# Reordering the mixer projections, the head preparation and the release of ring slots in a two-block Trainium2 kernel

**Trace summary.** One profiled execution on the slowest core, in us unless ns is written; L12 is line 12 of the kernel. 1 busy time (PEld: TensorE's weight loads), 2 busy tenths in 40 slices (PEclk: granted clock), 3 DMA queues, 4 the chain that ended last, 5 costly groups with the idle time before them and its releaser, 6 DMA issues. The chain is left out here.

```text
span 4094.1 us, 50797 instructions
## 1 busy us (share of the span) xinstructions
PE 3665.5 (90%) x21926; PEld 2344.3 (57%) x21926; DVE 1937.7 (47%) x2570; ACT 841.1 (21%) x1198; POOL 113.2 (3%) x96
## 2 busy tenths in 40 slices
PE   7999999899999999997969955699997739999996
PEld 3444478445777666766854423499996714444442
DVE  4334434424667777765444976655665360000001
ACT  2000000212444444432020124312211200000001
POOL 0000000000000000000000001100110000000000
PEclk9999999999999999998989976699998869999998
DMA  3011120210000000002030003410101417788785
GB/s 135 31 52 41 47 87 0 100 39 31 32 32 32 16 32 32 32 21 103 1 119 31 31 6 87 171 41 22 41 22 72 197 71 280 295 314 325 293 316 215
DMA packets 72916, 393.62 MB, mean 96 GB/s; under 512 B 5392, under 2 KB 35344, under 8 KB 54160
## 3 DMA queue, kind: packets, MB, share of 16 engines
q1 hardware_dynamic: 68112, 373.91, 23.5%
q0 software_dynamic: 4608, 16.78, 1.6%
HBM read 344.00 MB, written 46.66 MB: 95 GB/s over the span
## 5 line engine op out<-in xcount | busy, mean ns | idle before, releaser
L1212 PE MATMUL ps<-sb_ht,sb_ring 128*128 128x512 f32 x1024 | 444.5, 592 | 3.4 <-PEq L154 3.1
L2870 PE MATMUL ps<-sb_zt,sb_scr 128*128 128x512 f32 x1024 | 442.3, 592 | 1.1 <-ACT sb_scr L2934 1.1
L516 PE MATMUL ps<-sb_scr 128*128 128x256 f32 (+1 forms) x1248 | 408.6, 483 | 0.0
L2870 PEld LDWEIGHTS ps<-sb_zt,sb_scr 128*128 128x128 f32 x1024 | 194.5, 190 | 245.8 <-issue 244.4
L1212 PEld LDWEIGHTS ps<-sb_ht,sb_ring 128*128 128x128 f32 x1024 | 193.3, 190 | 241.6 <-issue 241.6
L516 PEld LDWEIGHTS ps<-sb_scr 128*128 128x128 f32 x1248 | 237.0, 190 | 162.2 <-issue 143.0
L516 PE MATMUL ps<-sb_ht,sb_scr 128*128 128x512 f32 (+1 forms) x736 | 273.6, 518 | 0.0
L516 PE MATMUL ps<-sb_ht,sb_ring 128*128 128x512 f32 x544 | 250.0, 605 | 16.6 <-PEq L154 16.6
L2870 PE MATMUL ps<-sb_ring,sb_scr 128*128 128x512 f32 x512 | 227.4, 597 | 9.8 <-DMA sb_ring<-in_expert_gate 7.4
L1315 PEld LDWEIGHTS ps<-sb_ring,sb_ht 128*128 128x128 f32 x2048 | 231.2, 192 | 7.7 <-issue 7.7
L2960 DVE TENSOR_SCALAR sb_scr<-ps,sb_par 128x1024 f32<-128x1024 f32 x16 | 20.5, 1284 | 450.6 <-PE ps L2870 450.6
(11 more groups left out here) (434 smaller groups left out, 5666.3 us busy)
## 6 DMA issues: line engine op xcount, KB each, us to landing
sb_ring<-in_expert_gate SPq DMA_DIRECT2D x32, 2048.0 KB, 14.4
sb_zt<-in_expert_up SPq DMA_DIRECT2D x32, 2048.0 KB, 18.1
sb_zt<-in_expert_down SPq DMA_DIRECT2D x32, 2048.0 KB, 7.5
sb_ring<-in_hgrn_heads SPq DMA_DIRECT2D x16, 1536.0 KB, 6.8
sb_ring<-in_pool_in SPq DMA_DIRECT2D x8, 2048.0 KB, 8.1
sb_zt<-rwkv_operands SPq DMA_DIRECT2D x16, 768.0 KB, 5.7
sb_ring<-in_mix_in SPq DMA_DIRECT2D x5, 2048.0 KB, 8.7
sb_scr<-in_x SPq DMA_DIRECT2D x16, 512.0 KB, 7.5
```

Source lines behind the costliest of these rows:

```text
L516: last = nc.tensor.matmul(out, lhsT=lhs[:, k, :], rhs=rhs[:, k, :], start=k == 0 and not add, stop=k == kt - 1, skip_group_check=add)
L1212: last = nc.tensor.matmul(M.ps[:, unit, half * 512:(half + 1) * 512], lhsT=w[:, k, cols], rhs=M.ht[:, k, half * 512:(half + 1) * 512], sta ...
L2870: last = nc.tensor.matmul(M.ps[:, unit, j * 512:(j + 1) * 512], lhsT=lhs[:, k, :], rhs=ww[:, k, :], start=k == 0, stop=k == KD - 1)
```

**Old kernel.**

| what | value |
|---|---|
| time, median of 3 runs | 4101.25 us (4097.66 to 4103.22) |
| profiled execution: its time, its span | 4095.84 us, 4094.1 us |
| PE busy | 3665.5 us, 90% |
| DVE busy | 1937.7 us, 47% |
| ACT busy | 841.1 us, 21% |
| window 2380 to 2480 us: PE, DVE busy, granted clock | 36.02 us, 77.66 us, 0.63 |
| window 2530 to 2580 us: PE, DVE, ACT busy, granted clock | 24.05 us, 37.97 us, 20.50 us, 0.69 |

**Task.**

```python
h = rms_norm_2(x, norm_mix_g[l])
p = h @ w_in[l]                                   # 1024 x 2560
q, pc, pr = jnp.split(p, [ATT_WIDTH, ATT_WIDTH + 2 * CONV_WIDTH], axis=-1)
mem_n = rms_norm_2(mem, norm_mem_g[l])
o_att = memory_cross_attention(q, mem_n, w_mk[l], w_mv[l])
o_conv = conformer_conv(pc, ...)                  # val * sigmoid(gate), then 31 taps, 384 channels
o_rwkv = rwkv7_bidirectional(pr, ...)
...
# in rwkv7_bidirectional, for both directions d
w = jnp.exp(-DECAY_SCALE * jax.nn.sigmoid(decay_w0[d] + jnp.tanh(wd) @ decay_up[d]))
a = jax.nn.sigmoid(iclr_a0[d] + ad @ iclr_up[d])
```

**Change tried.** It has three parts. In `out_projection` with four chunks the count of used chunks is raised when half of the units are through, in place of at the end. In `mixer_projections` the first three pairs are (value j, gate j) and the two query tiles come last of the first four; each convolution channel tile is multiplied with its gate as soon as its pair is there, and the taps are dealt out anew: 12 in each of pairs 1 to 4, 9 in each later one, always on the ready tile that has had the fewest. In `heads_prepare` the scores and transposes of later tiles stand between the two rank products of an item on TensorE, the second sigmoid pair comes after the logarithms and exponentials of the key norm on ScalarE, and VectorE no longer waits for the square sums ahead of `offsets(0)`.

```diff
@@ out_projection, tensor
-            pe.wait_ge(p3_mm, UNITS)
-            pe.sem_inc(W.used, chunks)
+                if chunks == 4 and u == TT // 2:
+                    pe.wait_ge(w_sums, 8)
+                    pe.wait_ge(p3_mm, TT // 2)
+                    pe.sem_inc(W.used, chunks)
+            if chunks == 2:
+                pe.wait_ge(p3_mm, UNITS)
+                pe.sem_inc(W.used, chunks)
@@ mixer_projections
-    WHAT = ((("value", 2), ("gate", 0)), (("gate", 1), ("gate", 2)), (("value", 0), ("value", 1)),
-            (("query", 0), ("query", 1)))
+    WHAT = tuple((("value", j), ("gate", j)) for j in range(CT)) + ((("query", 0), ("query", 1)),)
+    PLACE = (((1, 2), (0, 1)), ((1, 3), (0, 2)), ((0, 0), (0, 3)), ((1, 0), (1, 1)))
...
-                if q % 2 == 0:
+                if q == 0:
+                    W.wait(pe, n0 + 1)
+                if q == 0 or q >= RW0 and q % 2 == 0:
                     W.wait(pe, n0 + q // 2)
...
-                if q + 1 < PAIRS:
+                if q == RW0:
+                    p1(q)
+                if q + 1 < PAIRS and q + 1 != RW0:
                     p1(q + 1)
-                if q >= 2 and q % 2 == 0:
+                if q == RW0 - 1 or q >= RW0 and q % 2 == 0:
...
-            todo = [(k, a) for k in range(CONV_K) for a in range(CT)]
-            def some_taps(n):
+            count = [0] * CT
+            def some_taps(n, ready=CT):
                 for _ in range(n):
-                    conv_tap(nc, M, dve, taps, *todo.pop(0))
+                    a = min(range(ready), key=lambda j: count[j])
+                    conv_tap(nc, M, dve, taps, count[a], a)
+                    count[a] += 1
...
-                elif q == RW0 - 1:
-                    dve.wait_ge(first, RW0 - 1)
-                    dve.wait_ge(mixed, 5 * (RW0 - 1))
-                    dve.wait_ge(done, 2)
-                    for j in range(CT):
-                        mid = M.u[:, j, CPAD:CPAD + T]
-                        tt(mid, mid, val[:, j, :], ALU.mult).then_inc(glu, 1)
-                    dve.wait_ge(glu, CT)
-                ahead = (2, 2, 3, 2) if q >= RW0 else (2, 3, 4, 4) if q == RW0 - 1 else (0, 0, 0, 0)
+                elif 1 <= q < RW0:
+                    dve.wait_ge(first, q)
+                    dve.wait_ge(mixed, 5 * q)
+                    dve.wait_ge(done, q)
+                    mid = M.u[:, q - 1, CPAD:CPAD + T]
+                    tt(mid, mid, val[:, q - 1, :], ALU.mult).then_inc(glu, 1)
+                    dve.wait_ge(glu, q)
+                ready_tiles = min(q, CT)
+                ahead = (0, 0, 0, 0) if q == 0 else (3, 3, 4, 2) if q <= RW0 else (2, 2, 3, 1)
...
-            some_taps(len(todo))
+            some_taps(CT * CONV_K - sum(count))
@@ heads_prepare, tensor
             rank_up(1, 0)
+            pe.wait_ge(c_root, CT)
+            scores(0)
             rank_up(1, 1)
-            pe.wait_ge(c_root, CT)
             for n in range(6):
-                for k in (2 * n, 2 * n + 1):
-                    if 0 <= k - 2 < TT:
-                        turn(k - 2)
-                    if k < TT:
-                        scores(k)
-                    if 0 <= k - 3 < TT:
-                        output(k - 3)
...
-                    if 1 <= k < 7:
-                        store_item(k - 1)
+                k = 2 * n
+                if 0 <= k - 3 < TT:
+                    output(k - 3)
+                if 1 <= k < 7:
+                    store_item(k - 1)
+                if 0 <= k - 1 < TT:
+                    turn(k - 1)
+                if k + 1 < TT:
+                    scores(k + 1)
...
+                if 0 <= k - 2 < TT:
+                    output(k - 2)
+                if k + 1 < 7:
+                    store_item(k)
                 if n + 2 < 6:
                     pe.wait_ge(item_cp, min(2 * n + 1, 6))
                     rank_up(n + 2, 0)
+                if 0 <= k < TT:
+                    turn(k)
+                if k + 2 < TT:
+                    scores(k + 2)
...
+                if n + 2 < 6:
                     rank_up(n + 2, 1)
@@ heads_prepare, scalar
             sigmoids(0)
-            sigmoids(1)
-            act.wait_ge(sqd, 2)
+            act.wait_ge(ssq, CT)
             for a in range(CT):
-                act.wait_ge(ssq, a + 1)
                 act_(sq[:, a, :], PS[:, 1 + a, :], ACT.Ln, bias=eps_k).then_inc(c_root, 1)
             for a in range(CT):
                 act.wait_ge(c_root, a + 1)
                 act_(sq[:, a, :], sq[:, a, :], ACT.Exp, scale=-0.5).then_inc(c_root, 1)
+            sigmoids(1)
@@ heads_prepare, vector
-            dve.wait_ge(ssq, CT)
-            dve.sem_inc(sqd, 1)
             offsets(0)
```

More of the change, by code:

```diff
@@ L1658, in mixer_projections @@
     PAIRS, RW0 = 10, 4
-    WHAT = ((("value", 2), ("gate", 0)), (("gate", 1), ("gate", 2)), (("value", 0), ("value", 1)),
-            (("query", 0), ("query", 1)))
+    WHAT = tuple((("value", j), ("gate", j)) for j in range(CT)) + ((("query", 0), ("query", 1)),)
+    PLACE = (((1, 2), (0, 1)), ((1, 3), (0, 2)), ((0, 0), (0, 3)), ((1, 0), (1, 1)))
     def blocks(q):
[L1664 to L1667, removed]
+        if q < RW0:
+            (ca, a), (cb, b) = PLACE[q]
+        else:
+            ca = cb = q // 2
+            a, b = 2 * (q % 2), 2 * (q % 2) + 1
+        wa, wb = (slot_view(M, (n0 + x) % 2, KD, 512) for x in (ca, cb))
+        a, b = (slice(x * P, (x + 1) * P) for x in (a, b))
+        return wa[:, 0:4, a], wa[:, 4:8, a], wb[:, 0:4, b], wb[:, 4:8, b]
     def banks(q):
@@ L1766, in weight_sums @@
                 S1, S2, S3, _ = WS
-                if q % 2 == 0:
+                if q == 0:
+                    W.wait(dve, n0 + 1)
+                if q == 0 or q >= RW0 and q % 2 == 0:
                     W.wait(dve, n0 + q // 2)
@@ L1834, in _ @@
                 tt(u2, u2, b, ALU.add).then_inc(mixed, 1)
-                some_taps(ahead[0])
+                some_taps(ahead[0], ready_tiles)
                 dve.wait_ge(p7_mm, q + 1)
@@ L1838, in _ @@
                 tt(u3, u2, c, ALU.add).then_inc(mixed, 1)
-                some_taps(ahead[1])
+                some_taps(ahead[1], ready_tiles)
                 dve.wait_ge(p5_mm, q + 1)
@@ L1844, in _ @@
                     weight_sums(q + 1)
-                some_taps(ahead[2])
+                some_taps(ahead[2], ready_tiles)
                 dve.wait_ge(p4_mm, q + 1)
                 tt(out(q, 1, 0), u2, c, ALU.add).then_inc(mixed, 1)
-                some_taps(ahead[3])
+                some_taps(ahead[3], ready_tiles)
                 dve.wait_ge(p3_mm, q + 1)
@@ L2002, in _ @@
             rank_up(1, 0)
+            pe.wait_ge(c_root, CT)
+            scores(0)
             rank_up(1, 1)
-            pe.wait_ge(c_root, CT)
             for n in range(6):
-                for k in (2 * n, 2 * n + 1):
-                    if 0 <= k - 2 < TT:
-                        turn(k - 2)
-                    if k < TT:
-                        scores(k)
-                    if 0 <= k - 3 < TT:
-                        output(k - 3)
[L2013 to L2019, removed]
-                    if 1 <= k < 7:
-                        store_item(k - 1)
+                k = 2 * n
[7 more added lines that the diff above has]
+                    scores(k + 1)
+                if k == TT:
+                    pe.wait_ge(ex, AH * TT)
+                    channel_sum([M.conv[:, a, :] for a in range(CT)]).then_inc(cn_mean, 1)
+                if 0 <= k - 2 < TT:
+                    output(k - 2)
+                if k + 1 < 7:
+                    store_item(k)
                 if n + 2 < 6:
@@ L2024, in _ @@
                     rank_up(n + 2, 0)
+                if 0 <= k < TT:
+                    turn(k)
+                if k + 2 < TT:
+                    scores(k + 2)
+                if k == TT:
+                    pe.wait_ge(cn_sq, CT)
+                    pe.wait_ge(cn_cen, CT)
+                    channel_sum(cn_tiles).then_inc(cn_var, 1)
+                if n + 2 < 6:
                     rank_up(n + 2, 1)
-            output(TT - 1) if 2 * 6 - 1 - 3 < TT - 1 else None
             for p in range(CT):
```

**Effect.** The edit saved 1.6% of the run time.

| | before | after |
|---|---|---|
| median, in one comparison | 4099.45 us (4 runs, 4096.66 to 4103.22) | 4035.26 us (4 runs, 4029.77 to 4038.70) |
| ratio | 1 | 0.9842, 95% interval 0.9825 to 0.9859 |
| span of the profiled execution | 4094.1 us | 4031.9 us |

What follows compares the result with a forecast made beforehand. TensorE is 90% busy over the span, but the change was taken to act where it idles. Gains of 25 + 20 + 6 = 51 us lead to 4050 us, 8 in 10 between 4034 and 4070.

Steps and rivals of the forecast that it cites:

- Taps under TensorE's pairs: Mixer projections' end: 21 taps in a row (25.20 us) hide under pairs of 24.0 us, VectorE needing about 23; gain 25 us.
- Row maximum waiting for scores behind two rank products: Head preparation: VectorE idles 11 to 12 us a round; scores between the rank products bring the maximum earlier; gain 20 us.
- The start of the stage: Start of the head preparation: claimed to save about 2 us of that stage's 20 us.
- The three full rounds: Head preparation: rounds of about 33 us fall to 26 to 27 us, saving some 18 us over three.
- Memory rows behind two prefetched chunks: Norm with memory keys: ScalarE's 12.54 us wait falls to perhaps 5 us as the weight chunks land earlier; gain 6 us.
- The same release after the first block: Halfway release in the output projection after the first block: claimed to meet no wait on a DMA, so gain nothing.
- The forecast's way to end slower: VectorE passes TensorE's 24 us in pairs 1 to 4, head preparation rounds stretch 5 us each: 4115 us; slower: 0.02.

**Why the prediction was right, and where one step failed.**

The forecast was 4050 us, in a range of 4034 to 4070; measured were 4035.26 us, at its lower edge. The main cause of the 64 us is idle time taken out of the critical path at four barriers and waits: 28.8 us in the head preparation, 25.3 at the end of the mixer projections, 7.6 and 6.0 at two norm stages (1.9 given back in between), by the intervals of the two traces. Each part was also run alone on the old kernel: the release took 14 us off, the new order of the projections 28, the new order of the head preparation 30.

**Taps under TensorE's pairs, forecast 25 us: held.** From the last block sum to the next stage it took 8.3 us in place of 33.6. The ten pairs together took 243.0 us against 242.6, so the claim that about 23 us of VectorE's work fit under 24 us of a pair was right. With this part alone the kernel took 4071.45 us, 28 less than before.

**Row maximum waiting for scores behind two rank products, forecast 20 us: the mechanism held, the size was 28.8 us.** With only TensorE's order in the rounds put back, the kernel took 4054.05 us and the stage 190.1 us in place of 169.9, and VectorE again waited 11.6 us in a round for the scores. Two terms were too small:

- The start of the stage was put at 2 us. It gave 6.6 us to the end of the first item, and 7.0 in the run with the old order in the rounds. Before, both sigmoids of the second item stood ahead of the logarithms of the key norm on ScalarE, and the first scores wait for these logarithms: the scores began 29.6 us into the stage, and 22.7 us with the logarithms first. The start has three edits; that the order on ScalarE is the one that counts is read from the traces and was not measured alone.
- The three full rounds were put at 26 to 27 us. They took 27.8, 25.3 and 24.1 us, against 31.5, 33.7 and 33.6 before: 21.6 us less in place of 18. The forecast had no term for what denser work does to the clock. The granted clock of the rounds of before, from the windows view (length; busy time of PE, PEld, DVE, ACT, POOL with the number of instructions; granted clock; DMA share; GB/s), and then of after:

```profile
2478.70:2510.20 31.50, 18.71 (x72) 11.40 (x72) 19.92 (x22) 15.26 (x27) 3.35 (x2) 0.66 0.33 92
2510.20:2543.90 33.70, 20.50 (x81) 10.74 (x81) 21.54 (x22) 15.26 (x27) 4.64 (x2) 0.70 0.33 99
2543.90:2577.50 33.60, 18.50 (x78) 9.78 (x76) 21.77 (x23) 15.63 (x27) 4.65 (x2) 0.70 0.34 100
2577.50:2600.90 23.40, 16.13 (x64) 9.69 (x64) 21.38 (x21) 14.86 (x15) 4.66 (x2) 0.72 0.33 91
```

```profile
2441.20:2469.00 27.80, 18.70 (x74) 11.38 (x73) 20.02 (x21) 15.15 (x27) 3.34 (x2) 0.62 0.38 104
2469.00:2494.30 25.30, 19.31 (x83) 12.22 (x83) 21.49 (x22) 15.26 (x28) 4.65 (x2) 0.81 0.44 131
2494.30:2518.40 24.10, 16.65 (x84) 10.53 (x82) 21.98 (x23) 15.42 (x27) 4.65 (x2) 0.86 0.48 140
2518.40:2545.90 27.50, 19.51 (x62) 10.63 (x63) 21.44 (x20) 15.14 (x15) 4.66 (x2) 0.77 0.28 77
```

VectorE is busy about 20 us in the first of these rounds and 21.4 to 22.0 in the others, before and after, and the third round of after leaves it only 2 us of idle time. In the rounds where the granted clock reads 0.81 and 0.86 and not 0.70, the second rank products behind the scores ran at the upper of the two levels, 2.4 GHz (1.88 and 1.98 us for four records), and before, in the same place, at 1.2 GHz (3.78 us). The Trainium skill, "TensorE: Matmul & The Clock Gate", section "Part 1: The HAM clock gate", says that TensorE runs at 1.2 GHz behind idle stretches and at 2.4 GHz behind sustained work; with that these rows agree in the main, 3.78 us behind waits and 1.98 us in the dense rounds.

How much is order and how much is clock can be read from the traces. The first round of after took 3.7 us less than before though its granted clock was lower, 0.62 against 0.66. In the run with the head preparation changed and all else as before, the third round's chain of rank product, transposes and scores ran near the lower level and took 7.3 us; that round took 26.9 us, 6.7 less than before. In the whole change the same chain took 4.1 us and the round 24.1. So in that round some 7 us are order and some 3 us are clock. A run of the old order with TensorE kept busy by filler products does not decide it: one rank product came to 1.98 us and the round took 34.0 us, but the filler also held that product back by 2.1 us.

The fourth round gave 4.1 us back (27.5 against 23.4 us): the sum over the convolution channels comes later in TensorE's order, and VectorE waits 4.05 us for it. The end of the stage gained 4.6 us: a wait of 4.56 us for ScalarE's inverse root of the channel variance is gone. In all 6.6 + 21.6 - 4.1 + 4.6 = 28.7 us, to rounding the 28.8 of the stage.

**Memory rows behind two prefetched chunks, forecast 6 us: held.** ScalarE's wait fell from 12.54 to 6.18 us. Of the 7.6 us up to the first reciprocal for these rows 1.5 were given back at once, as the first key products took 10.23 us in place of 8.86.

**The same release after the first block, forecast nothing: this step failed.** It read "meets no wait on a DMA, so nothing". There was a wait on DMAs, under another name: VectorE's 6.50 us and TensorE's 7.8 us "<-PEq", the barrier. The sync engine ends the norm stage by waiting for eight row stores, and these took 14.3 us (median) to land behind 4 MB of weights on the same queue, 5.5 us without them. The last landed at 757.4 us, 0.9 us before the next stage began; after, all had landed before VectorE was done. That was worth 6.0 us in the whole change and 5.7 us with the release alone (4085.49 us against 4099.56). With the weights issued behind the stores, and no earlier release, the next stage too began 12.9 us after the first transpose and not 18.8 (its first product at 15.7 us, as the weights came late). The Trainium skill, "DMA: Bandwidth & Descriptors", section "Queues, rings and completion order", says that each DMA engine consumes the descriptors of a ring in ring order; by that rule stores issued behind 4 MB wait for it, and the trace agrees (14.3 against 5.5 us to landing).

The terms as measured are 25.3 + 28.8 + 7.6 + 6.0 - 1.5 - 0.4 = 65.8 us, against 64 us between the medians; the stretches with unchanged code gave 3.6 us back between the two traces, which leaves the 62.2 us of their spans. The missed stage (6.0) and the undersized head preparation (8.8) make up the 15 us between forecast and result, which put the result 1.3 us inside the stated range.

The forecast's way to end slower, VectorE pushed past TensorE in pairs 1 to 4 and rounds stretched by a later second rank product, did not come: the pairs kept their length, and the second rank product, which before waited 2.54 us for its sigmoid in each full round, waited at most 0.45 us in the first three.

**What to carry to other kernels.**

When a transfer is moved in a queue, list every wait behind that queue, the stores that a stage's end waits for too: in the profile such a wait stands as a barrier and names no DMA. Where a product waits for a buffer that another engine empties, put independent work that a third engine waits for between the two. Work that fills another engine's idle time is worth moving in whole: 21 taps, 25 us, went under products that did not get longer.

**What the runs showed that was not expected.**

- Rank products doubled in speed once a round had less idle time, 3.78 to 1.98 us, and were back at 3.78 us behind a wait of 2.54 us in the run with filler products, where the product just ahead had taken 1.98 us. In the run with the head preparation alone a rank product behind 2.56 us of waiting (at 2499.72 us) took 1.98 us, so the length of the last wait alone does not tell the level.
- Code that is identical and runs ahead of every change took 739.6 us in the trace of before and 740.0 to 743.6 us in the other seven. That is as much as some of the terms here, so they were read from intervals inside their stage.
- The three parts measured alone sum to more than the whole: 14 + 28 + 30 = 72 us against 64 us. Each has an interval of some 5 to 7 us to either side, which covers the difference; by stage intervals they nearly add up. Whether they also overlap in part is not settled.
